# Wide feed-forward products: two array tiles of 64 rows in place of the whole array

## The diff under test

In `feature_wide` a step is now six matmuls in place of two. Each of the three products (high weights with high input, high weights with low input, low weights with high input) is made twice: once with rows 0 to 63 of the weights and the input, into the first bank of the unit's pair, and once with rows 64 to 127, into the second bank. Each of the six loads its own weights of 64 x 128 and streams 256 columns. The two banks now hold the two partial sums over the rows, with both halves `ch` in each; `wide_parts` gives whole banks accordingly. The copy, the addition and all that follows them are unchanged, and the sum of the two parts is the same value as before up to the order of the additions.

```diff
+ROWS_HALF = P // 2
...
-            both = wide_bank(n)[:, :].rearrange("p (c s t) -> p s c t", c=2, s=2)
+            both = wide_bank(n)[:, :].rearrange("p (s c t) -> p s c t", s=2, c=2)
             return both[:, 0, :, :], both[:, 1, :, :]
...
                     high, low = high_part(u), low_part(u)
-                    sums = wide_parts(n)[0]
                     for ch in range(2):
-                        both = wide_bank(n)[:, 2 * T * ch:2 * T * (ch + 1)].rearrange("p (s t) -> p s t", s=2)
+                        cols = slice(ch * P, (ch + 1) * P)
                         for k in range(u.kc):
-                            cols = slice(ch * P, (ch + 1) * P)
-                            pe.matmul(both, high[:, k, cols], x_parts[:, :, k, :], start=k == 0, stop=False,
-                                      skip_group_check=True)
-                            mm = pe.matmul(sums[:, ch, :], low[:, k, cols], x[0][:, k, :], start=False, stop=k == b.kc - 1,
-                                           skip_group_check=True)
+                            for m_, (w, xs) in enumerate(((high, x[0]), (high, x[1]), (low, x[0]))):
+                                for r, part in enumerate(wide_parts(n)):
+                                    rows = slice(ROWS_HALF * r, ROWS_HALF * (r + 1))
+                                    mm = pe.matmul(part[:, ch, :], w[rows, k, cols], xs[rows, k, :], start=k + ch + m_ == 0,
+                                                   stop=k == b.kc - 1 and m_ == 2, skip_group_check=True)
                     mm.then_inc(sem("mm_done"), 1)
```

## The computation

```python
def swiglu(h, w_gate_up, w_down):
    gt, up = jnp.split(h @ w_gate_up, 2, axis=-1)
    return (jax.nn.silu(gt) * up) @ w_down
```

## Where the time went without the edit

| | before |
|---|---|
| device time, three runs | 2091.34, 2093.38, 2095.08 us |
| span of the profiled execution | 2091.0 us |
| VectorE busy | 1128.4 us (54%) |
| ScalarE busy | 706.5 us (34%) |
| HBM | 313 GB/s over the span |
| chain that ended last | PE 74%, DMA 21%, DVE 3%, ACT 1% |
| of it at lines 1040 and 1042 | 10% |

### Profiler output for the unedited kernel

One profiled execution on the slowest core, in us unless ns is written; L12 is line 12 of the kernel. 1 busy time (PEld: TensorE's weight loads), 2 busy tenths in 40 slices (PEclk: granted clock), 3 DMA queues, 4 the chain that ended last, 5 costly groups with the idle time before them and its releaser, 6 DMA issues.

```text
span 2091.0 us, 28505 instructions
## 1 busy us (share of the span) xinstructions
PE 2021.9 (97%) x11518; PEld 1339.9 (64%) x11518; DVE 1128.4 (54%) x1735; ACT 706.5 (34%) x932; POOL 3.1 (0%) x10
## 2 busy tenths in 40 slices
PE   8999999999999999999999999999999999999998
PEld 7999998853333333333333333388788898888887
DVE  6998898642222222221222212268798676657764
ACT  4334554521111111111111111165555443545543
POOL 0000000000000000000000000000000000000000
PEclk9999999999999999999999999999999999999999
DMA  9544759999999999999999999963488756646752
GB/s 340 190 170 174 282 200 368 362 395 401 427 428 428 427 429 428 429 428 428 429 428 429 428 429 428 418 227 112 149 290 282 264 188 216 212 161 202 249 172 82
DMA packets 188011, 654.91 MB, mean 313 GB/s; under 512 B 10992, under 2 KB 76528, under 8 KB 162704
## 3 DMA queue, kind: packets, MB, share of 16 engines
q1 hardware_dynamic: 187920, 653.59, 80.4%
HBM read 652.50 MB, written 1.06 MB: 313 GB/s over the span
## 4 chain that ended last, share of the span: by engine, by line
PE 74%; DMA 21%; DVE 3%; ACT 1%; issue 0%; SPq 0%; DVEq 0%; ACTq 0%
DMA ring<-w_down 21%; PE front L1019 19%; PE front L1070 15%; PE front L1321 10%; PE pair L1349 8%; PE front L1040 5%; PE pair L1040 2%; PE front L1042 2%; PE front L977 2%; PE pair L1389 2%; PE pair L1301 1%; PE pair L1042 1%; PE front L1331 1%; DMA ring<-w_in 1%; DVE ring_low L2304 1%; PE pair L1118 1%
## 5 line engine op out<-in xcount | busy, mean ns | idle before, releaser
L2304 DVE TENSOR_TENSOR ring_low<-ring,w_high 128x2048 fp32r<-128x2048 f32 (+1 forms) x179 | 404.8, 2267 | 133.9 <-ACT w_high L1701 133.3
L1321 PE MATMUL front<-ring,arena 128*64 128x512 f32 x1808 | 403.1, 595 | 9.8 <-DMA ring<-w_gu 9.6
L1701 ACT ACTIVATE w_high<-ring 128x2048 fp32r<-128x2048 f32 (+1 forms) x179 | 338.2, 1893 | 178.7 <-PE front L1070 78.0
L1019 PE MATMUL front<-x_parts,w_high 128*128 128x256 f32 x2048 | 373.8, 285 | 10.7 <-DVE ring_low L2504 9.1
L2800 DVE TENSOR_TENSOR arena<-front,par 128x512 f32<-128x512 f32 x64 | 44.0, 687 | 619.4 <-PE front L1331 619.4
L1019 PEld LDWEIGHTS front<-x_parts,w_high 128*128 128x128 f32 x2048 | 321.4, 193 | 14.4 <-issue 11.7
L1321 PEld LDWEIGHTS front<-ring,arena 128*64 128x64 f32 x1808 | 125.8, 137 | 277.8 <-issue 243.9
L1019 PE MATMUL front<-x_parts,ring_low 128*128 128x256 f32 x1024 | 290.6, 284 | 0.0
L1070 PE MATMUL front<-w_high,arena_r 128*128 128x512 f32 x736 | 229.4, 390 | 1.3 <-DVE ring_low L2304 0.7
L1349 PE MATMUL pair<-ring,arena 128*64 128x512 f32 x864 | 195.1, 597 | 26.7 <-DMA ring<-w_down 26.7
L1019 PEld LDWEIGHTS front<-x_parts,ring_low 128*128 128x128 f32 x1024 | 197.4, 193 | 0.0
(11 more groups left out here) (366 smaller groups left out, 2358.3 us busy)
## 6 DMA issues: line engine op xcount, KB each, us to landing
ring<-w_gu SPq DMA_DIRECT2D x113, 2048.0 KB, 23.6
ring<-w_down SPq DMA_DIRECT2D x57, 2048.0 KB, 25.4
ring<-ffn_w_gate_up SPq DMA_DIRECT2D x44, 1024.0 KB, 7.7
ring<-ada_w SPq DMA_DIRECT2D x20, 2048.0 KB, 8.7
ring<-ret_w_in SPq DMA_DIRECT2D x12, 2048.0 KB, 7.9
ring<-w_in SPq DMA_DIRECT2D x10, 2048.0 KB, 8.0
arena<-w_gu SPq DMA_DIRECT2D x10, 2048.0 KB, 14.4
ring<-ffn_w_down SPq DMA_DIRECT2D x8, 2048.0 KB, 8.5
```

The lines of the kernel that those rows point to most:

```text
L1019: mm = pe.matmul(acc_bank[:, ch * T:(ch + 1) * T], w[:, k, ch * P:(ch + 1) * P], xs[:, kk, :], start=kk + ch + n == 0, stop=kk == b.kc - 1 ...
L1321: mm = pe.matmul(bank[b][64 * o:64 * o + 64, :], xgT[:, k // 4, k % 4, :], gu_cols(b_in, j, D * o + 512 * b), start=k == 0, stop=k == DC - 1)
L1701: nc.scalar.activation(high_part(u), raw_part(u), ACT.Copy).then_inc(sem("w_high"), 1)
L2304: V.tensor_tensor(low_part(u), raw_part(u), high_part(u).bitcast(F32), ALU.subtract).then_inc(sem("w_low"), 1)
```

## Forecast, written ahead of the run

TensorE was taken as the bound, busy 97%, with only the distance between matmul starts counting in the wide units. Streams 5.1 plus changes of tiling 1.6 made plus 6.7 us on 2093.4, thus 2100; range 2076 to 2190.

## Measured

Run time stayed within half a per cent, up by 0.44%.

The changed kernel takes 2101.88 us (median of 4 runs, 2100.05 to 2103.72) where the one before takes 2092.38 (4 runs): ratio 1.0044, 95% interval 1.0029 to 1.0058, so 6 to 12 us slower. The forecast was 2100, plus 6.7 us: the difference came out 2.8 us larger by these medians, and with the fourth run of the kernel before, 2091.37, its median is 1.0 lower than the one that the forecast started from.

What follows compares the result with a forecast made beforehand.

Steps and rivals of the forecast that it cites:

- A pair of row tiles costs one full-height matmul: Wide units: two half-height fp32r matmuls of 256 columns run together in 0.120 us, so a step takes 0.360.
- Three streams cost 5.1 us more than one long and one short: Wide steps: 0.360 us instead of 0.352, plus 0.008 times 640 steps, plus 5.1 us.
- Changes of tiling, 1.6 us: Around the wide units: four new switches between whole array and 64 rows per layer, 0.2 us each, two layers.
- The clock: Whole kernel: PE's clock is fully granted in every slice, so no step is cheaper or dearer for it.
- Instructions: Wide steps: twelve instead of four, one every 30 ns; taken as no limit, bounds 25 ns and 61 ns.
- the rival of the starved TensorE: Wide units: instructions cannot be fed every 30 ns; at 40 ns a step is 0.480 us, 2177 in all; chance 0.20.
- Weight loads: Wide steps: six loads of 64 x 128 go in pairs 0.11 us apart, hidden under the 0.120 stream pairs; no cost.
- The 13 ns: Each fp32r matmul pays about 0.013 us over its stream, once, whatever its length.
- the first rival: Wide units: the 0.013 us extra shrinks in row tiles; pair 0.107 to 0.110, step 0.327, 2079 us; chance 0.18.
- little more: Wide step of the kernel before: a small extra, beyond two payments of 0.013 us, for the split 512 columns.
- The cover: Wide units: gaps hide VectorE and ScalarE work; VectorE would be next only below about 101 us for layer 0.
- 0.352 of the prediction: Wide units of the kernel before: us per step, from layer 1's 114.5 us for 320 steps less about 1.9.

Runs made afterwards that it cites:

- e1: Changed kernel with the tiling undone: three whole-array matmuls of 256 columns per wide step; 2098.36 us against 2092.64 for the kernel before.
- e3: Changed kernel with the second feature half of each wide unit on the whole array, 80 changes of tiling instead of 8; 2117.22 us against 2092.64 before.
- e5: Changed kernel with 192 of the 256 tokens streamed in the wide units, weight loads the same; 2094.93 us, one run.
- e7: Changed kernel with the tiling undone (three whole-array matmuls of 256 columns) and weights of 64 columns instead of 128; 2093.67 us, one run.
- e6: Kernel before with the two input parts interleaved by chunk, so the 512 streamed columns are one contiguous run; 2092.38 us against 2092.64.
- e2: Changed kernel with each step's six matmuls reordered: three of the upper rows, then three of the lower; 2100.71 us, one run.
- e10: Changed kernel with all 48 upper-row matmuls of a unit first, then its 48 lower-row ones; 2372.33 us, one run.

## Review

### Why the prediction was right

*A pair of row tiles costs one full-height matmul.* Right, and to the nanosecond: 0.120 us in fp32r, though the trace had pairs in float32 alone. e1 is the direct proof, the same 0.120 and a step of 0.360 without any tiles.

*Three streams cost 5.1 us more than one long and one short.* Measured 5.4 (e1's stretches against those before).

*Changes of tiling, 1.6 us.* Measured 0.4 inside each stretch (changed against e1, with the 0.10 behind its first pair), 0.09 ahead of it and 0.2 behind it, 1.4 together; e3 gives 0.18 for one, a tenth less than the 0.2.

*Sum.* 6.7 forecast; 5.4 + 1.4 = 6.8 by its terms and 6.9 by VectorE's starts, 7.3 and 9.5 by the medians of two sets of runs, whose intervals hold all of these. The streams were put 0.3 too low and the changes of tiling 0.2 too high; that the two nearly cancel is luck, though a small one.

*The clock.* The prediction reads the nines of rows 1 as a clock fully granted. A nine is 90% or more, and there was a slow part: 0.63 in the window from 440 to 446 us of the trace before. In the wide units it was full, so the sum is untouched; but the 3.4 us by which the first two traces differ ahead of them lie there.

*Instructions.* One each 30.4 ns was held for 117 us, so the rival of the starved TensorE is out at this rate; where it would begin was not tried. The 81 ns of the Trainium skill for a load with its matmul of 128 columns (page "TensorE: Matmul & The Clock Gate", section "Back-to-back issue gap") is no limit of issue: here it is 117.5 / 1935 = 61 ns, held for the whole stretch, for a stream of twice the columns.

*Weight loads.* They pair as forecast and are hidden at 256 columns; e5 shows a next limit at about 0.11, and that it is the loads is likely, not shown.

*The 13 ns.* The price was right where it counted, but what I wrote of it was too simple. It does not shrink in row tiles, so the first rival is out. It is not a fixed sum for each start either (0.1135 or 0.120 in e7), and the "little more" of the long stream is not its second run of columns (e6).

*The cover.* I took VectorE to leave room down to 101 us. In e5, with pairs at 0.112, VectorE is busy 99.80 of 110.00 us in layer 0 and TensorE stands still between units by only half a microsecond more than the pace explains (two gaps of 0.34 us). In layer 1, though VectorE is busy only 83.54 of 110.80 us there, one gap is 0.89 us:

```profile
PE front L1042 <- DVE ring_low L2304: 0.6, 1, 0.6
```

The chain behind it starts with a weight transfer that took 9.08 us, then ScalarE's high part and VectorE's low part of that unit. e7 has such a wait of 0.8 us in layer 0. So at 110 to 112 us the cover holds but for a microsecond, and what first shows through is the arrival of weights, not VectorE's busy time; below that it was not tried.

### What to carry to other kernels

Here, dividing a full-height product into row tiles gave nothing: each half took the time of the whole, side by side, so that besides the changes of tiling (0.2 us each) the only effect left was the number of streams in a row. Count starts as well as columns; one stream of 512 columns is cheaper than two of 256 by the price of a start, here about 8 ns a step and 0.25% of the kernel. A float32 row of the trace could stand in for fp32r in how tiles overlap, as the price per stream was taken from an fp32r row.

### What the runs showed of the hardware that I had not expected

- TensorE starts matmuls of free rows ahead of earlier ones in its queue: past two of them without loss (e2), past three at most where 48 stand in the way, so that three pairs meet (e10).
- The distance between fp32r starts has several steady values for the same instructions. 64-column weights: 0.1135 or 0.120. In the kernel before a unit's 32 matmuls take 5.54 us from first to last start up to the break at line 1141, and 5.43 in four of the last five units of each layer, 2% faster, for no reason that I found in the program. So the 0.352 of the prediction is a mean of two paces.
- In e10, with half of the rows idle in turn and PE busy all the time, the granted clock fell to 0.5 (the 1.2 GHz level) some 175 us into each of the two stretches, and single starts went from 0.12 to 0.21 us. It came back 5 to 6 us after each stretch, in line 1070's matmuls on the whole array. At full clock, by their pace ahead of the fall, the stretches would be some 219 and 218 us (my estimate), together 208 above the kernel before; they are 252 each, so the clock cost another 68 of the 279. That the idle rows are the cause was not tried apart.
